# A new order of the opening and of the second stage's first items in a hybrid Hyena, Fourier and RG-LRU layer

### What does this kernel compute?

```python
h = rmsnorm(x, n1) * (1 + sc1) + sh1
u = h @ w_in
u_hy, u_fn, u_rx, u_ry, u_g = jnp.split(u, SPLITS, axis=-1)
kf = hyena_filters(L, fw1, fb1, fw2, fb2, fw3, ffreq)      # 3-layer sine MLP, normed, rfft
y_a = hyena_branch(u_hy, hcw, hcb, kf, hbias).astype(dt) @ w_a
y_b = fnet_branch(u_fn).astype(dt) @ w_b
xr = depthwise_conv(u_rx, rcw, rcb, RG_CONV // 2, RG_CONV - 1 - RG_CONV // 2)
h_f, s_f = rglru_scan(xr, wr[0], br[0], wi[0], bi[0], lam[0], rg_h0[:, 0], False, reset)
h_b, s_b = rglru_scan(xr, wr[1], br[1], wi[1], bi[1], lam[1], rg_h0[:, 1], True, reset)
y_c = ((h_f + h_b).astype(dt) * jax.nn.gelu(u_ry)) @ w_c
ga, gb, gc = jnp.split(jax.nn.sigmoid(u_g), 3, axis=-1)
x = x + g1 * ((ga * y_a + gb * y_b + gc * y_c) @ w_o)
h = rmsnorm(x, n2) * (1 + sc2) + sh2
gt, up = jnp.split(h @ w_gu, 2, axis=-1)
x = x + g2 * ((jax.nn.silu(gt) * up) @ w_down)
```

### Which lines change?

In the opening, `w3` and `w3l` move from the middle of the own-token Fourier sums to behind the last `fp`; block 0 of the projection comes right behind them, and the first taps behind block 0, not ahead of it. Two pairs of modulation tiles (`ada` 1, 0 and 1, 1) come ahead of block 0, and the later ones move two blocks forward. The loads of `fwd` and `decay` start later. In the second stage, the memory plan is laid so that the chunks `u_in`, `x_new`, `xr` and `r_mats` lie over buffers of the first stage that die early; their first loads are issued in the last blocks of the first stage. The first transposes and gates come ahead of the four `x2` tiles, and `first_over` is awaited only ahead of the spectra loads and of `Ve`. The stream `xr` is no longer loaded a second time by DMA: ScalarE copies it from `x_new`. `inv` and `inv_own` are loaded by GpSimd, apart.

```diff
-    s += [("gb", 4), ("f1s", 0), ("ada", 0, 3), ("gb", 5), ("ada", 0, 4), ("w3", 0), ("gb", 6), ("ada", 0, 5)]
-    s += [("w3l", 0), ("gb", 7), ("ada", 0, 6), ("ada", 0, 7), ("gs", 0), ("h", 0), ("fp", 0), ("fp", 1), ("split", 0)]
-    s += [("taps", 0, 0), ("fp", 2), ("fp", 3), ("taps", 0, 1), ("split", 1), ("sq", 0, 1)]
+    s += [("gb", 4), ("f1s", 0), ("ada", 0, 3), ("gb", 5), ("ada", 0, 4), ("gb", 6), ("ada", 0, 5)]
+    s += [("gb", 7), ("ada", 0, 6), ("ada", 0, 7), ("gs", 0), ("h", 0), ("fp", 0), ("fp", 1), ("split", 0), ("fp", 2)]
+    s += [("fp", 3), ("w3", 0), ("ada", 1, 0), ("w3l", 0), ("split", 1), ("ada", 1, 1), ("blk", 0)]
+    s += [("taps", 0, 0), ("taps", 0, 1), ("sq", 0, 1)]
     due = []
     for n in range(BLOCKS):
         u, step = divmod(n, 4)
         s += [("nrm", u)] if step == 1 else [("kc", u)] if step == 2 else []
         s += ([("conv", n - 1)] if n else []) + ([("brow", u)] if step == 1 else [])
         s += [("bf", n)] + ([("sq", u, 0)] if step == 0 else [])
-        s += ([("split", n + 1)] if 0 < n < BLOCKS - 1 else []) + [("blk", n)] + due
+        s += ([("split", n + 1)] if 0 < n < BLOCKS - 1 else []) + ([("blk", n)] if n else []) + due
         due = [("K", n)]
...
-        q, kk = 1 + n // KD, n % KD
-        s.append(("ada", q, kk))
+        q, kk = 1 + (n + 2) // KD, (n + 2) % KD
+        s += [("ada", q, kk)] if q < MOD_GROUPS else []
...
-    s = [("x2", 0), ("x2", 1), ("x2", 2)] + fill(1) + [("x2", 3), ("tr", 0, 0), ("rgG", 0), ("vbe", 0, 0)] + fill(2)
-    s += [("rgE", 0), ("vbo", 0, 0)] + fill(2) + [("rgM", 0), ("Ve", 0, 0), ("rgT", 0)] + fill(1)
+    s = [("tr", 0, 0), ("rgG", 0), ("vbe", 0, 0), ("x2", 0), ("x2", 1), ("x2", 2), ("x2", 3), ("rgE", 0)]
+    s += [("vbo", 0, 0)] + fill(2) + [("Ve", 0, 0), ("rgM", 0)] + fill(3) + [("rgT", 0)] + fill(1)
...
         mixers = ExitStack()
+        vt = sb(mixers, "vt", [P, NL, HC])
         ab = sb(mixers, "ab", [P, 16, HC])
+        x1t = sb(mixers, "x1t", [P, NL, HC])
+        t_b = sb(mixers, "t_b", [P, RUN])
+        temps = sb(mixers, "temps", [P, 12, HC])
+        r_b, i_b, a_b = (sb(mixers, f"{x}_b", [P, RUN]) for x in "ria")
         spec = sb(mixers, "spec", [P, 23, HC])
-        temps = sb(mixers, "temps", [P, 12, HC])
-        k_in = [sb(mixers, f"k_in{s}", [P, 2, HC]) for s in range(K_IN)]
-        vt = sb(mixers, "vt", [P, NL, HC])
-        x1t = sb(mixers, "x1t", [P, NL, HC])
         u_in = [sb(mixers, f"u_in{s}", [P, L]) for s in range(2)]
-        r_b, i_b, a_b, t_b = (sb(mixers, f"{x}_b", [P, RUN]) for x in "riat")
         xr, x_new = sb(mixers, "xr", [P, 2 * L + 2]), sb(mixers, "x_new", [P, L])
         r_mats = sb(mixers, "r_mats", [P, 2 * SLOTS, P])
+        k_in = [sb(mixers, f"k_in{s}", [P, 2, HC]) for s in range(K_IN)]
...
+        def filter_over(eng):
+
+            eng.wait_ge(taps_made, len(UNITS))
+            eng.wait_ge(tapsum_made, 2 * len(UNITS))
+            SMALL.filled(eng, ("nrm", len(UNITS) - 1))
...
+                if (kind, i) == ("split", BLOCKS - 1):
+                    filter_over(sp)
+                    load_chunks(0)
...
+            stream_to(TILE[OWN_PROJ[0]] + RAW)
...
                 if kind == "tr":
-                    if (i, item[2]) == (0, 0):
-                        sp.wait_ge(first_over, 1)
-                        load_chunks(0)
                     n_u += 1
                     if n_u < 2 * HALVES:
                         load_chunks(n_u)
                     if n_u == 1:
-                        sp.dma_start(inv[:], dr["inv"]).then_inc(inv_in, 16)
-                        sp.dma_start(inv_own[:], dr["inv_own"]).then_inc(inv_in, 16)
+                        sp.wait_ge(first_over, 1)
+                        sp.wait_ge(ada_used, MOD_TILES)
                 if kind == "vbe":
...
-            pool.wait_ge(ada_used, 2 * KD)
+            def load_stream(n):
+                if n:
+                    pool.wait_ge(stream_made, n)
+                pool.dma_start(x_new[:], dr["u_s"][8 + n]).then_inc(xnew_in, 16)
+                if n:
+                    pool.wait_ge(*A.done_at(("gate", n - 1, 1, PAIRS - 1)))
+                pool.dma_start(r_mats[:], dr["r_mats"][n]).then_inc(mats_in, 16)
+
+            OPEN.filled(pool, ("fp", 2))
             pool.dma_start(fwd[:], dr["fwd"]).then_inc(const_in, 16)
             for kind, i, *_ in PH1:
                 if kind == "conv":
                     WIDE.taken(pool, ("blk", i))
                     pool.dma_start(dr["u_s"][i], u_out[i % U_OUT][:]).then_inc(u_stored[i % U_OUT], 16)
+                    if i == BLOCKS - 3:
+                        filter_over(pool)
+                        stored(pool, 8)
+                        load_stream(0)
             for s in range(KST):
                 pool.wait_ge(kst_stored[s], 16 * len([u for u in K_UNITS if K_AT[u] % KST == s]))
             for s in range(U_OUT):
@@ -761,16 +787,12 @@
             SMALL.all_taken(pool)
             pool.sem_inc(first_over, 1)
 
-            for n in range(KD):
-                if n:
-                    pool.wait_ge(stream_made, n)
-                pool.dma_start(x_new[:], dr["u_s"][8 + n]).then_inc(xnew_in, 16)
-                if n:
-                    pool.wait_ge(*A.done_at(("gate", n - 1, 1, PAIRS - 1)))
-                pool.dma_start(r_mats[:], dr["r_mats"][n]).then_inc(mats_in, 16)
-                if n:
-                    pool.wait_ge(xr_used, n)
-                pool.dma_start(xr[:, 0:L], dr["u_s"][8 + n]).then_inc(xr_in, 16)
+            WIDE.filled(pool, ("blk", BLOCKS - 1))
+            pool.dma_start(inv[:], dr["inv"]).then_inc(inv_in, 16)
+            for n in range(1, KD):
+                load_stream(n)
+                if n == 2:
+                    pool.dma_start(inv_own[:], dr["inv_own"]).then_inc(invown_in, 16)
...
-                    if item == ("ry", 0):
-                        WIDE.all_taken(pe)
...
                 if kind == "rgG":
+                    if i == 0:
+                        WIDE.all_taken(pe)
                     pe.wait_ge(mats_in, 16 * (i + 1))
...
+            def lay_stream(n):
+
+                act.wait_ge(xnew_in, 16 * (n + 1))
+                if n == 0:
+                    act.wait_ge(pad_set, 1)
+                else:
+                    act.wait_ge(xr_used, n)
+                own(fn(xr[:, 0:L], x_new[:], ACT.Copy))
+                own(fn(xr[:, bass.ds(turn, L)], x_new[:, ::-1], ACT.Copy))
+                own(fn(xr[:, bass.ds(head, OWN)], x_new[:, bass.ds(head, OWN)], ACT.Copy))
+                act.sem_inc(stream_made, 1)
...
-
-            def lay_stream(n):
-
-                act.wait_ge(xr_in, 16 * (n + 1))
-                act.wait_ge(xnew_in, 16 * (n + 1))
-                if n == 0:
-                    act.wait_ge(pad_set, 1)
-                own(fn(xr[:, bass.ds(turn, L)], x_new[:, ::-1], ACT.Copy))
-                own(fn(xr[:, bass.ds(head, OWN)], x_new[:, bass.ds(head, OWN)], ACT.Copy))
-                act.sem_inc(stream_made, 1)
+                    if i == BLOCKS - 2:
+                        lay_stream(0)
 
...
+                    if item == ("Ve", 0, 0):
+                        dve.wait_ge(first_over, 1)
...
```

More of the change, by code:

```diff
@@ L567, in build_program @@
         raw_in = [sem(f"raw_in{s}") for s in range(RAW)]
-        inv_in, k_loaded = sem("inv_in"), [sem(f"k_loaded{s}") for s in range(K_IN)]
+        inv_in, invown_in, k_loaded = sem("inv_in"), sem("invown_in"), [sem(f"k_loaded{s}") for s in range(K_IN)]
         u_loaded = [sem(f"u_loaded{s}") for s in range(2)]
-        xr_in, xnew_in, mats_in, xr_used = sem("xr_in"), sem("xnew_in"), sem("mats_in"), sem("xr_used")
+        xnew_in, mats_in, xr_used = sem("xnew_in"), sem("mats_in"), sem("xr_used")
         stream_made, pad_set = sem("stream_made"), sem("pad_set")
@@ L640, in build_program, with stored @@
         at_pair = {f: 0 if f in (0, 4, 8, 1, 5) else 1 for f in range(BINS)}
+        def stored(eng, n):
+            eng.wait_ge(u_stored[n % U_OUT], 16 * (n // U_OUT + 1))
+        def filter_over(eng):
+            eng.wait_ge(taps_made, len(UNITS))
+            eng.wait_ge(tapsum_made, 2 * len(UNITS))
+            SMALL.filled(eng, ("nrm", len(UNITS) - 1))
         def product_parts(f):
@@ L676, in _, with load_chunks @@
             stream_to(TILE["ada", 15] + 1)
+            def load_chunks(n):
+                hf, part = divmod(n, 2)
+                for s, x in enumerate(TR_CHUNKS[part]):
+                    if n:
+                        last_hf, last_part = divmod(n - 1, 2)
+                        sp.wait_ge(*B.done_at(("tr", last_hf, TR_CHUNKS[last_part][s], 1)))
+                    stored(sp, CH * part + 2 * hf + s)
+                    sp.dma_start(u_in[s][:], dr["u_s"][CH * part + 2 * hf + s]).then_inc(u_loaded[s], 16)
             for kind, i, *rest in PH1:
+                if (kind, i) == ("split", BLOCKS - 1):
+                    filter_over(sp)
+                    load_chunks(0)
                 if kind == "ada":
```

(39 more changed lines are left out.)

### Where does the old version spend its time?

The page is one execution under the profiler, slowest core; times in us unless marked ns, Lnnn a source line. Parts: engine busy times, 40 slices in busy tenths (PEclk is TensorE's granted clock), DMA queues, the critical chain, the costliest instruction groups (busy, mean ns, idle before and its releaser), DMA issues.

```text
span 1027.5 us, 11362 instructions; the slowest of 8 cores (978.3 to 1027.5 us)
## 1 busy us (share of the span) xinstructions
PE 891.8 (87%) x4256; PEld 788.1 (77%) x4256; DVE 608.3 (59%) x1003; ACT 310.2 (30%) x554; POOL 22.3 (2%) x45
## 2 busy tenths in 40 slices
PE   1999999799799698658789878589799989999995
PEld 0666888588588587657689767489699989999994
DVE  2698987967988987175777897867713120000002
ACT  3536322212322312253576647572000010000001
POOL 0000000000000000000000000000000000000000
PEclk9988989789789788777888868798888888888888
DMA  8387352463434345794338334117236546655651
GB/s 257 137 255 238 123 159 98 163 190 108 159 117 144 132 139 180 240 292 165 114 122 269 138 123 141 64 46 233 81 110 190 190 154 192 198 187 189 187 193 50
DMA packets 54530, 166.13 MB, mean 162 GB/s; under 512 B 5990, under 2 KB 16699, under 8 KB 53580
## 3 DMA queue, kind: packets, MB, share of 16 engines
q1 hardware_dynamic: 38716, 129.88, 40.1%
q0 software_dynamic: 5904, 26.09, 7.2%
q10 hardware_dynamic: 9856, 9.44, 2.6%
HBM read 146.85 MB, written 18.53 MB: 161 GB/s over the span
## 4 chain that ended last, share of the span: by engine, by line
PE 63%; DVE 21%; ACT 6%; DMA 5%; issue 4%; DVEq 1%; SPq 1%; ACTq 0%
PE ps L908 25%; PE ps L1021 6%; PE ps L783 5%; PE ps L784 5%; PE ps L785 5%; PE ps L881 5%; PE ps L966 3%; DMA raw<-in_weights 2%; DVE temps L1475 2%; PE ps L830 2%; DVE temps L1476 2%; DVE taps L1295 2%; PE ps L823 2%; DVE spec L1484 1%; DMA u_in<-scratch_u_s 1%
## 5 line engine op out<-in xcount | busy, mean ns | idle before, releaser
L908 PE MATMUL ps<-h,raw 128*128 128x171 f32 x704 | 125.5, 346 | 2.8 <-DVE h L1586 2.8
L908 PEld LDWEIGHTS ps<-h,raw 128*128 128x128 f32 x704 | 122.3, 219 | 3.7 <-issue 3.0
L908 PE MATMUL ps<-h_own,raw 128*128 128x171 f32 (+1 forms) x576 | 102.4, 348 | 19.1 <-DMA raw<-in_weights 14.9
L908 PEld LDWEIGHTS ps<-h_own,raw 128*128 128x128 f32 x576 | 100.4, 221 | 20.5 <-DMA raw<-in_weights 15.5
L783 PE MATMUL ps<-h_hi,w_hi 128*128 128x512 f32 x256 | 109.4, 427 | 0.4
L785 PE MATMUL ps<-h_hi,w_lo 128*128 128x512 f32 x256 | 107.6, 420 | 0.0
L784 PE MATMUL ps<-h_lo,w_hi 128*128 128x512 f32 x256 | 107.5, 420 | 0.0
L1601 DVE TENSOR_TENSOR acts<-acts,ps 128x171 f32<-128x171 f32 x22 | 7.3, 332 | 164.1 <-PE ps L908 164.1
L1140 ACT ACTIVATE kst<-ps 128x512 f32<-128x512 f32 (+1 forms) x40 | 22.2, 555 | 169.7 <-PE ps L881 162.0
L943 PE MATMUL ps<-ab,fwd 128*128 128x256 f32 x256 | 64.0, 414 | 4.6 <-DVEq L1477 4.6
L881 PE MATMUL ps<-ab,fwd 128*128 128x256 f32 x256 | 67.4, 425 | 0.0
(11 more groups left out here) (220 smaller groups left out, 1366.1 us busy)
## 6 DMA issues: line engine op xcount, KB each, us to landing
raw<-in_weights SPq DMA_DIRECT2D x194, 512.0 KB, 4.0
k_in<-scratch_k_s SPq DMA_DIRECT2D x36, 256.0 KB, 3.7
scratch_u_s<-u_out POOLq DMA_DIRECT2D x16, 512.0 KB, 3.4
scratch_k_s<-kst ACTq DMA_DIRECT2D x32, 256.0 KB, 3.9
r_mats<-in_r_mats POOLq DMA_DIRECT2D x8, 896.0 KB, 5.3
x_tok<-in_x SPq DMA_DIRECT2D x8, 512.0 KB, 14.7
x_new<-scratch_u_s POOLq DMA_DIRECT2D x8, 512.0 KB, 4.2
xr<-scratch_u_s POOLq DMA_DIRECT2D x8, 512.0 KB, 4.0
```

The source lines that it names most:

```text
L908: ins = mm(ring.place(u)[:, 0:width], w_at(k), x_at(k), start=k == 0, stop=k == count - 1)
```

### How long did it take before?

| | |
|---|---|
| time, median of 3 runs | 1018.77 us (1016.21 to 1021.87) |
| profiled execution, its own time | 1029.59 us |
| its span on the slowest core (core 3) | 1027.5 us |
| spans of the eight cores | 978.3 to 1027.5 us |
| granted TensorE clock, mean of core 3 | 0.840 |
| TensorE matmul busy | 891.8 us (87%) |
| VectorE busy | 608.3 us (59%) |
| ScalarE busy | 310.2 us (30%) |
| HBM traffic | 146.85 MB read, 18.53 MB written |

### What happened to the run time?

New time over old: 1.0092, so slower.

| | before | changed |
|---|---|---|
| time, median (5 runs each) | 1018.77 us | 1029.52 us |
| spread | 1016.21 to 1023.14 us | 1025.78 to 1053.97 us |
| ratio, 95% interval | | 1.0092 (1.0052 to 1.0133) |
| HBM read | 146.85 MB | 142.65 MB |

The changed kernel is 0.9% slower. In its profiled execution core 5 is the slowest, with a span of 1027.7 us; the execution took 1029.52 us. The 4.2 MB less that are read are the second loads of `xr`. The ratio leaves out the execution of 1053.97 us, in which all cores had a lower clock, and in the profiled execution of before cores 0 to 3 had a lower clock than the others, so that the two spans are not to be set against each other.

The account below looks back on a forecast made before the run. The prediction took TensorE as the limit almost everywhere. It summed +13 us in the opening, -19 us at the border of the stages and +4 us for copies to -2 us, so 1016 us, range 1002 to 1030 us.

Parts of the forecast that it names:

- way to the slower side: Whole kernel: taps' chain pushed back further, 17 us lost; copies cost all 7 us; only 15 us won at border: 1028 us.
- The opening, +13 us: End of opening: the taps' 20 us chain starts only after block 0, so block 1 starts about 13 us later.
- The border of the stages, -19 us: Start of second stage: waits of 9.09 us for chunks and 14.61 us for a weight tile go; 19 us counted won.
- The copies by ScalarE, +4 us: Seven later blocks of second stage: ScalarE's forward copy adds 1.04 us to each, perhaps 4 us on the path.

### Why the prediction missed

The time was predicted as 1016 us, range 1002 to 1030 us, with most of the weight on faster or equal. It was 1029.52 us, inside the range, but 0.9% slower where no change to speak of was forecast. The prediction added up a loss of 13 us in the opening, a gain of 19 us at the border of the stages and a cost of 4 us for copies. The loss came, the gain came only by half. Its way to the slower side ended at 1028 us, near the measured time, but by other terms: 17 us lost, 15 us won and 7 us of copies, where about 12, 9.8 and at most 1 us were measured. That it lies near is luck.

**Main cause of the slower time.** In the new opening the matmuls of the first filter's taps stand behind block 0 of the projection, and modulation sums that VectorE used to make later come ahead of the taps. VectorE starts on the taps at 113.41 us and not at 98.75 us. Its chain of 20.2 us, up to the matmul that sums for the filter's norm ahead of block 1, used to lie under block 0; now TensorE idles 13.00 us for it, where it idled 0.79 us. From the first Fourier product to the norm sum it is 54.4 us, before 41.5 us. With the whole old opening put back and the new second stage kept, the kernel was faster than the kernel before (ratio 0.9923, 0.9858 to 0.9988); the new opening alone made spans at the full clock 11.2 us longer. How much of the late start is the place of the taps' products and how much the moved modulation sums was not parted: both end within 0.2 us of 113.41 us.

**The opening, +13 us: right in place and nearly in size.** The prediction said that block 1 would wait for a chain beginning near 112 us and ending near 132 us; on the slowest core it began at 113.41 and ended at 133.4 us. As a mean over the cores the norm sum starts at 131.2 us, before at 119.3 us, which is 11.8 us later, as the Fourier products begin 1.1 us earlier. The loss stood at the end of the first stage, as forecast: on cores 6 and 7, with nearly the same clock in both profiles, the stretch from the norm sum to the second stage is 273.1 and 273.2 us before and 274.3 and 272.7 us changed. It gave the wrong reason for part of it, though: that block 1 stands behind the norm sum in TensorE's order, and that TensorE sets the pace in what follows. With the norm sum moved behind block 1, TensorE waited 3.06 and 8.34 us just ahead of block 2, and the second stage began no sooner (401.79 against 401.33 us). VectorE works from the taps to the split of block 2's weights with a single pause, 2.17 us for squares made by ScalarE, so its late start was paid where TensorE next needed it.

**The border of the stages, -19 us: the step that failed.** The prediction took both waits of TensorE there, 9.09 us for the first chunks and 14.61 us for a weight tile, as gone. The first went, as its loads now lie in the first stage. The second stayed, 11.79 us: SyncE and GpSimd issue 1 MB of spectra, the inverse matrices `inv`, the next block of the stream and the next gate matrices (the last three 3.2 MB by their sizes) within 1.8 us of the tile, and its product started 17.7 us behind its issue. Only 9.8 us were won. With `inv`, the next stream block and the next gate matrices held until the tile's product was done, the product started 6.5 us behind the issue and the wait was 1.22 us. The stretch from the start of the second stage to the first inverse product, as a mean over the cores, was 88.5 us before, 78.7 us changed and 68.7 us with these loads held, and that kernel took 0.9872 (0.9806 to 0.9939) of the time before. So 19 us were there to be had, but the change moves the large loads beside the tile, not away from it. The Trainium skill says on the page "DMA: Bandwidth & Descriptors", under "Issuing engines are not separate DMA queues", that transfers started by different engines run on the same 16 DMA engines and interleave; the landing of weight tiles in 17.4 us here against 4.3 us as a median of the whole kernel, and in 6.4 us with the others held, agrees.

**The copies by ScalarE, +4 us: too large.** The change lets ScalarE copy the forward part of the stream, which a load brought before. Where such a copy stands open it adds 1.09 us to the wait of the gate products (3.19 against 2.10 us), but with the forward part loaded by DMA again the stretch between the two inverse groups was only 0.7 us shorter, and full-clock spans did not fall.

**The sum.** With the measured terms it is 12.9 - 1.1 - 9.8 + 1 = 3.0 us. At the full clock it was measured as 0.6 us (the loss of the new opening alone less the gain of the new second stage alone) and as 5.2 us (two cores of another chip, whose spans scatter by some 9 us). The comparison that counts gave 0.9%, about 9.4 us, with an interval that begins at 5.3 us. The profiles of that comparison have 2.7 us more behind the second inverse group, and this is no work of the changed instructions: in later runs, at mostly higher clocks, the same stretch took 330.5 us with the old second stage and 329.7 to 332.4 us in four runs with the new one. That the rest above some 3 to 5 us goes with the granted clock of the executions as well was not shown; it stays open.

### What carries over to other kernels?

Before an item is moved behind a block of matmuls, look at whose chain it starts: if the helper engine has no slack in the next blocks, its later start is paid nearly in full (here the norm sum, and block 1 behind it, came 11.8 us later), and another order on TensorE only moves the wait. Loads that are taken off one instant have to go to a time at which nobody waits for a small transfer; check what each large load will run beside, not only that it is issued early enough. Price each wait for a transfer by what will still be under way beside it: here one wait at the border went, and the other, for a weight tile, kept 11.79 of its 14.61 us.

### What did the runs show of the hardware?

After the 13 us without a matmul, TensorE ran for 5.9 us at half clock. Stretches of the changed kernel, core 5 (columns: stretch, busy us and instructions of PE, PEld, DVE, ACT and POOL, granted clock, DMA share, GB/s):

```profile
120.70:133.60 12.90, 0.00 (x0) 0.01 (x1) 11.25 (x18) 5.03 (x7) 0.00 (x0) 0.70 0.00 0
133.60:139.50 5.90, 5.87 (x14) 4.70 (x15) 5.32 (x8) 2.52 (x3) 0.13 (x1) 0.50 0.51 158
139.50:148.50 9.00, 9.00 (x38) 7.44 (x37) 8.61 (x13) 0.00 (x0) 0.41 (x1) 0.90 0.18 74
```

The granted 0.50 is the lower level, 1.2 GHz, and matmuls of 512 columns started 0.43 us apart (135.47 and 135.90 us), where later ones start 0.23 to 0.26 us apart: for the dozen in that stretch some 2 us on top of the wait. The Trainium skill, "TensorE: Matmul & The Clock Gate", section "Wait — 56ns, not 53.3ns?", gives 426.7 ns from start to start for 512 columns at 1.2 GHz; the rows agree.

The cores of one execution differ in granted clock by stretch. With the old opening put back, the stretch from 119 to 393 us held fewer matmuls on core 0 than on core 3 of the same run:

```profile
119.00:393.00 274.00, 251.43 (x1000) 207.07 (x1001) 234.87 (x347) 71.34 (x84) 8.79 (x17) 0.86 0.48 153
```

```profile
119.00:393.00 274.00, 244.53 (x1048) 200.65 (x1048) 245.75 (x365) 75.07 (x89) 9.06 (x17) 0.94 0.49 161
```

The first is core 0, at 0.86, the second core 3, at 0.94. From the norm sum to the second stage core 0 took 285.8 us and core 3 273.4 us for the same instructions. The difference of 12.4 us is as much as the whole loss of the opening, so a change of a few us has to be read from stretches at one clock.
